# Order of copies, transposes and weight splits at the start and at the end of layer one

### What is the reference?

```python
D_MODEL, SEQ, A_HEADS, A_HEAD_DIM, KV_LORA, B_ROPE, CHUNK = 1024, 1024, 8, 64, 256, 64, 64
h = _rmsnorm(x, norm_a[l])
q, k, v, g = jnp.split(h @ w_in_a[l], [A_QK, 2 * A_QK, 2 * A_QK + A_WIDTH], axis=-1)
q = _rope(q.reshape(b, s, 2 * A_HEADS, A_HEAD_DIM), pos)
k = _rope(k.reshape(b, s, 2 * A_HEADS, A_HEAD_DIM), pos)
...
# _diff_core
s = jnp.einsum('bqhd,bkhd->bhqk', q, k) * (A_HEAD_DIM ** -0.5)
p = _masked_softmax(s, q_pos, k_pos).reshape(b, A_HEADS, 2, sq, -1)   # mask by chunks of 64 frames
a = p[:, :, 0] - lam * p[:, :, 1]
o = jnp.einsum('bhqk,bkhe->bqhe', a, v)
...
o = _rmsnorm(o, subln_a[l]) * (1.0 - lam_init)
o = o.reshape(b, s, A_WIDTH) * jax.nn.silu(g)
x = x + o @ w_out_a[l]
kv_a = _rmsnorm(x, norm_kv) @ w_dkv          # the latent and its rotary key
```

### Which lines change?

At the start (all roles but the sample's): work of tile 2 (its split and squares) and the split of head one's first weights leave step 0 and go behind the keys and queries of pair 0 in step 1; tile 3's split goes to the end of step 1. At the end (`fill`): the keys and queries of the last pair are turned at the end of step STEPS-1 instead of in step STEPS, and both its scores come first in step STEPS, ahead of the transposes of the probabilities; output tiles are turned and copied later by up to a step. Of the first four latent weights, two are split after each half of tile 0's residual addition, and the second four in tile 1's turn instead of at the end of tile 0's. The heads of output tile 2 are loaded before x of tile 1.

```diff
--- before.py
+++ after.py
@@ -427,9 +427,7 @@
-            if fill and t < 2:
-                return late_items(1) if t == 0 else range(0)
-            return late_items(t)
+            return range(0) if fill else late_items(t)
@@ -608,6 +606,8 @@
                 if fill:
...
                         load_item(n)
+                    sp.wait_ge(turned, at[("o", 0, 1)] + 1)
+                    load_heads(sp, 2, ORDER[2])
                 load_x1(1)
...
                 wait(sp, k_stored[0], 16 * own_before(STEPS - 1, 0))
@@ -626,7 +626,7 @@
                             load_item(n)
...
                         load_own(t)
-                    if t + 2 < N:
+                    if t + 2 < N and not (fill and t == 0):
                         sp.wait_ge(turned, at[("o", t, 1)] + 1)
...
                     if x1_rows(ORDER[t]) is not None:
@@ -684,11 +684,13 @@
                     pe.wait_ge(q_doubled, m + 1)
...
                         pe.wait_ge(masks_ready, 1)
-                    wait(pe, exp_done, 2 * m)
+                    wait(pe, exp_done, 2 * m - 1 if fill and m == STEPS - 1 else 2 * m)
                     if t == SAMPLE:
...
                     wait(pe, exp_done, 2 * m + 1)
+                elif fill and m == STEPS - 1:
+                    pe.wait_ge(exp_done, 2 * m)
                 for j, (bank, k0, n) in enumerate(role.score_chunks(t, 2 * mp if t != SAMPLE else 0)):
...
                     pe.matmul(out, qh[:, mp, :], km[:, mp, k0:k0 + n], start=True, stop=False)
@@ -956,33 +958,37 @@
                 elif proj:
...
                     project(c, range(0, first))
-                if mid:
+                ending = fill and c == STEPS
+                if mid and not ending:
                     turn_qk(c - 1)
-                if fill and c == STEPS:
-                    turn("o", 0, 1)
...
                     project(c, range(first, cut))
+                if ending:
+                    scores(c - 1, 0)
+                    scores(c - 1, 1)
                 if old:
                     turn_a(c - 2, 0)
-                if mid:
+                if ending:
+                    turn("o", 0, 1)
+                if mid and not ending:
                     scores(c - 1, 0)
...
                     scores(c - 1, 1)
+                if fill and c == STEPS + 1:
+                    turn("o", 1, 1)
                 if old and tile_of(c - 2) != SAMPLE:
...
                     project(c, range(cut, KC))
-                if mid and tile_of(c - 1) != SAMPLE and not short:
+                if mid and tile_of(c - 1) != SAMPLE and not short and not ending:
                     scores(c - 1, 1)
...
                     turn_a(c - 2, 1)
-                if fill and c == STEPS:
-                    turn("o", 1, 0)
-                if fill and c == STEPS + 1:
-                    turn("o", 1, 1)
+                if fill and c == STEPS - 1:
+                    turn_qk(c)
                 if old:
...
                     turn_a(c - 2, 2)
@@ -992,7 +998,8 @@
                     scores(c - 1, 1)
...
                     turn("o", 0, 0)
-                if fill and c == STEPS:
+                if ending:
+                    turn("o", 1, 0)
                     out(0, 0, range(KC))
...
                     out(1, 0, range(KC))
@@ -1106,6 +1113,9 @@
                     if t >= 1:
...
                         hi("x", t - 1, 1)
+                    if fill and t == 1:
+                        for n in late_items(1):
+                            split_item(n)
                     if lead:
...
                     if t + 1 < N and not (fill and t == 0):
@@ -1113,9 +1123,6 @@
                         hi("o", t + 1, 1)
...
                         act.wait_ge(gains_loaded, 16)
-                        if fill:
-                            for n in late_items(0):
-                                split_item(n)
                     if t >= 1:
...
                     for j in range(2):
@@ -1123,6 +1130,9 @@
                         act.wait_ge(added, 2 * t + j + 1)
...
                                        accum_out=x_ssq[:, t, j:j + 1]).then_inc(x_squared, 1)
+                        if fill and t == 0:
+                            for n in late_items(0)[2 * j:2 * j + 2]:
+                                split_item(n)
                     if lead and t >= 2:
...
                         behind(t)
@@ -1160,6 +1170,19 @@
                     dst = p1[:, 0:n]
...
                                ACT.Exp, bias=nmax[:, mp:mp + 1], accum_out=sums[:, m % 2, mp:mp + 1]).then_inc(exp_done, 1)
+
+            def queries_keys(m):
+                t = tile_of(m)
+                wait(act, qk_turned, m + 1)
+                wait(act, s_done, 2 * m)
+                for mp, (own, other) in enumerate(halves):
+                    act.activation(km[own, mp, t * P:(t + 1) * P], tr[own, P:2 * P], ACT.Copy)
+                    last = act.activation(qh[own, mp, :], tr[own, 0:P], ACT.Copy, scale=A_SCALE)
+                last.then_inc(qk_hi, 1)
+                act.wait_ge(qk_hi, m + 1)
+                for mp, (own, other) in enumerate(halves):
+                    last = act.activation(qh[other, mp, :], f32(qh[own, mp, :]), ACT.Copy)
+                last.then_inc(q_doubled, 1)
...
                 if tail:
@@ -1175,19 +1198,16 @@
                     if m % N in role.own_at:
...
                     act.activation(v[:, (m // N) % 2, t, :], pj[:, m % 2, 256:384], ACT.Copy, scale=r[:, m % N:m % N + 1]).then_inc(vg_read, 1)
-                    wait(act, qk_turned, m + 1)
-                    wait(act, s_done, 2 * m)
-                    for mp, (own, other) in enumerate(halves):
-                        act.activation(km[own, mp, t * P:(t + 1) * P], tr[own, P:2 * P], ACT.Copy)
-                        last = act.activation(qh[own, mp, :], tr[own, 0:P], ACT.Copy, scale=A_SCALE)
-                    last.then_inc(qk_hi, 1)
-                    act.wait_ge(qk_hi, m + 1)
-                    for mp, (own, other) in enumerate(halves):
-                        last = act.activation(qh[other, mp, :], f32(qh[own, mp, :]), ACT.Copy)
-                    last.then_inc(q_doubled, 1)
-                if fill and c == STEPS:
-                    hi("o", 0, 1)
-                if not role.sample:
+                    if fill and c == STEPS:
+                        hi("o", 0, 0)
+                    else:
+                        queries_keys(m)
+                if late and c == 1:
+                    split_x(2)
+                    square_x(2)
+                    for n in items_in(0):
+                        split_item(n)
+                elif late and c > 1:
                     prepare(c, proj)
...
                     act.wait_ge(lam_step, 2)
@@ -1195,19 +1215,28 @@
                         act.activation(lams[:, 2 + j:3 + j], lams[:, j:j + 1], ACT.Exp).then_inc(lam_exp, 1)
...
                     copy_aT(c - 2, 0)
+                    if fill and c == STEPS:
+                        hi("o", 0, 1)
+                    if fill and c == STEPS + 1:
+                        hi("o", 1, 1)
                     copy_aT(c - 2, 1)
...
                     copy_aT(c - 2, 2)
-                if c + 2 < N:
+                if fill and c == STEPS - 1:
+                    queries_keys(c)
+                if c + 2 < N and (role.sample or c > 1):
                     split_x(c + 2)
...
                     exps(c - 1, 1)
-                if fill and STEPS - 1 <= c <= STEPS + 1:
-                    hi(*(("o", 0, 0), ("o", 1, 0), ("o", 1, 1))[c - STEPS + 1])
+                if late and c == 1:
+                    prepare(c, proj)
+                    split_x(3)
+                if fill and c == STEPS:
+                    hi("o", 1, 0)
                 if c >= STEPS:
@@ -1433,6 +1465,15 @@
                 dve.tensor_reduce(nmax[:, mp:mp + 1], sc[:, ch[0][0]:ch[0][0] + len(ch), 0:ch[0][2]], AX.XY, ALU.max,
...
+            def queries_keys(m):
+                wait(dve, qk_hi, m + 1)
+                keys = slice(tile_of(m) * P, (tile_of(m) + 1) * P)
+                for mp, (own, other) in enumerate(halves):
+                    dve.scalar_tensor_tensor(out=ql[own, mp, :], in0=tr[own, 0:P], scalar=A_SCALE, in1=f32(qh[own, mp, :]),
+                                             op0=ALU.mult, op1=ALU.subtract)
+                    last = dve.tensor_tensor(km[other, mp, keys], tr[own, P:2 * P], f32(km[own, mp, keys]), ALU.subtract)
+                last.then_inc(qk_lo, 1)
+
             def step(c, proj, mid, old, tail):
...
                     m = c - 2
@@ -1447,17 +1488,16 @@
                                              in1=p0[:, m % 2, 0:n], op0=ALU.mult, op1=ALU.add).then_inc(a_ready, 1)
...
                     m, t = c - 1, tile_of(c - 1)
-                    wait(dve, qk_hi, m + 1)
-                    keys = slice(t * P, (t + 1) * P)
-                    for mp, (own, other) in enumerate(halves):
```

(31 more changed lines are left out.)

### What does the profiler show before the change?

How to read it: one execution, slowest core, us unless ns; L and a number is a source line. 1 busy time by engine, 2 the same in 40 slices (tenths; PEclk the granted TensorE clock), 3 DMA queues, 4 the chain that set the end, 5 groups by cost and what they waited for, 6 DMA issues and landing times. The chain is left out here.

```text
span 773.2 us, 12727 instructions; the slowest of 8 cores (637.7 to 773.2 us)
## 1 busy us (share of the span) xinstructions
PE 728.8 (94%) x4082; PEld 605.2 (78%) x4082; DVE 472.1 (61%) x1187; ACT 418.2 (54%) x1225; POOL 260.6 (34%) x547
## 2 busy tenths in 40 slices
PE   2599999999999999999999999999979899999986
PEld 1378888888888888888888888888868688888774
DVE  2478867776777677677767757776764633233331
ACT  3568755666566566656656656666564422222331
POOL 0145444334434343443444334444432011111210
PEclk9989999999999999999999999999989899999999
DMA  5844111111111111111111111111313852562530
GB/s 150 257 140 158 39 38 46 41 42 35 52 38 39 38 49 42 35 52 38 38 36 52 42 34 41 50 38 36 106 38 92 267 185 79 166 190 70 210 114 8
DMA packets 53931, 62.26 MB, mean 81 GB/s; under 512 B 6112, under 2 KB 35168, under 8 KB 53856
## 3 DMA queue, kind: packets, MB, share of 16 engines
q1 hardware_dynamic: 53472, 60.77, 25.8%
q10 hardware_dynamic: 384, 0.59, 0.2%
HBM read 55.28 MB, written 6.06 MB: 79 GB/s over the span
## 5 line engine op out<-in xcount | busy, mean ns | idle before, releaser
L111 PE MATMUL core_banks<-core_wide_h,core_a_store 128*128 128x512 f32 x512 | 215.6, 421 | 14.9 <-DVE core_wide_l L1236 13.5
L113 PE MATMUL core_banks<-core_wide_h,core_a_store 128*128 128x512 f32 x512 | 204.4, 399 | 0.0
L112 PE MATMUL core_banks<-core_wide_l,core_a_store 128*128 128x512 f32 x512 | 204.0, 398 | 0.0
L1161 ACT ACTIVATE core_a_p<-core_banks,core_a_nmax 128x256 f32<-128x256 f32 (+7 forms) x128 | 94.9, 743 | 74.5 <-DVE core_a_nmax L1433 71.1
L111 PEld LDWEIGHTS core_banks<-core_wide_h,core_a_store 128*128 128x128 f32 x512 | 98.3, 192 | 33.6 <-DVE core_a_store L1246 15.6
L113 PEld LDWEIGHTS core_banks<-core_wide_h,core_a_store 128*128 128x128 f32 x512 | 97.7, 191 | 23.2
L112 PEld LDWEIGHTS core_banks<-core_wide_l,core_a_store 128*128 128x128 f32 x512 | 98.4, 192 | 17.3
L1533 POOL TENSOR_TENSOR core_a_roped<-core_a_xcos,core_a_xsin 128x128 f32<-128x128 f32 x128 | 83.0, 667 | 72.3 <-DVE core_a_xsin L1482 72.3
L1147 ACT ACTIVATE core_a_aT<-core_banks 128x512 f32<-128x512 f32 (+2 forms) x96 | 47.3, 493 | 108.4 <-PE core_banks L715 108.3
L1433 DVE TENSOR_REDUCE core_a_nmax<-core_banks 128x1 f32<-128x256 f32 (+7 forms) x128 | 97.0, 758 | 4.4
L1541 POOL TENSOR_SCALAR core_a_c<-core_a_ssq,core_a_rinv 128x1 f32<-128x1 f32 x64 | 23.1, 361 | 166.0 <-ACT x_first L1168 166.0
(11 more groups left out here) (188 smaller groups left out, 1251.7 us busy)
## 6 DMA issues: line engine op xcount, KB each, us to landing
raw<-in_w_in_a SPq DMA_DIRECT2D x62, 256.0 KB, 2.7
core_uv<-in_x SPq DMA_DIRECT2D x8, 512.0 KB, 5.2
scratch_o<-core_a_og SPq DMA_DIRECT2D x64, 64.0 KB, 1.5
raw<-in_w_out_a SPq DMA_DIRECT2D x16, 256.0 KB, 3.7
core_uv<-scratch_o SPq DMA_DIRECT2D x8, 512.0 KB, 5.6
core_a_p<-in_x SPq DMA_DIRECT2D x8, 512.0 KB, 4.0
core_own_ring<-in_w_b SPq DMA_DIRECT2D x16, 256.0 KB, 6.2
core_w_out_b<-in_w_out_b SPq DMA_DIRECT2D x2, 2048.0 KB, 12.9
```

The lines of the kernel that those rows point to most:

```text
L111: pe.matmul(out, stat[0], mov[0], start=first, stop=False)
L112: pe.matmul(out, stat[0], mov[1], start=False, stop=False)
L113: return pe.matmul(out, stat[1], mov[0], start=False, stop=last)
L1161: act.activation(dst.rearrange("p (b n) -> p b n", b=len(ch)), sc[:, ch[0][0]:ch[0][0] + len(ch), 0:ch[0][2]], ACT.Exp, bias=nmax[:, mp:mp ...
```

### What were the times without the change?

| what | value |
|---|---|
| median of 3 runs | 776.11 us (774.7 to 776.16) |
| the profiled execution: its time | 775.34 us |
| the profiled execution: span of the slowest core | 773.2 us |
| spans of cores 0 to 7 | 637.7, 679.5, 764.3, 765.7, 773.2, 769.5, 768.0, 773.2 us |
| TensorE busy (core 7) | 728.8 us, 94% |
| VectorE, ScalarE, GpSimd busy | 61%, 54%, 34% |

### What did the forecast say?

TensorE was taken to bound the slowest cores (94% busy on the core profiled). Start 7, last pair 2.5 and first normed tile 3 sum to 12.5 us, taken as 11: 765 us, range 760.5 to 770.5.

### Faster or slower?

The kernel now needs 1.3% less time.

The changed kernel is 1.3% faster: the ratio to the kernel before is 0.9873, with a 95% interval of 0.9849 to 0.9897, so 766.1 us for 776.0. For the changed kernel the ratio rests on two runs, of 765.35 and 766.39 us, as in its other two, of 834 and 845 us, one die ran at a lower clock.

What follows compares the result with a forecast made beforehand.

Steps and rivals of the forecast that it cites:

- The start: First scores of the kernel: copies put first win 5 us of idle and about 2 us of clock, 7 us in all.
- The 5: Before the first scores: TensorE waits 5.77 us for key and query copies; 5 us of idle taken as won.
- The step that failed: Start: with the copies first, tile 2's split is still ready near 35 us, for the next projection.
- the 2 forecast: Behind the first pause: clock of 0.69 over 10 us, 3.1 us lost; a shorter pause should save about 2.
- The last pair: End of layer one: keys turned a step sooner, so the first output sums start some 2.5 us sooner, not 6.
- A pause of about 2 us: End of layer one: of two gaps, 2.00 and 1.95 us, a gap of about 2 us stays.
- the term sized too small: End of layer one: clock behind the two gaps, 0.52 for five microseconds, 2.4 us lost before the change.
- The feared cost: End of layer one: 1.8 us of copies come ahead of the exponential that the combine of pair 62 needs.
- The first normed tile: TensorE waits 3.25 us there, then clock 0.69; adding ahead of half the latent weights wins 2 us, and 1 of clock.
- The cut from 12.5 to 11 us: Sum of all gains: lowered because the gains at the end lean on transfers, DMA engines 81% busy from 610 to 620 us.
- The point that no core would be left behind: All cores within 10 us of the slowest have the same start, so none becomes the new limit.

### Why was the prediction right in its time and where its steps were off?

The measured time, 766.1 us, is 1.1 us from the forecast 765. The main cause is the one forecast: TensorE, which bounds the slowest cores, stood behind copies that waited in ScalarE's and VectorE's queues after work for later loads, and the new order shortens these waits; with them went most of the halved clock that followed. On cores 4 to 7 TensorE's stages became 11.3 us shorter: 4.1 at the start, 3.4 between pair 62's turned keys and the first output sums, 3.8 after them. With the start's part alone the kernel took 772.56 us (ratio 0.9952), with the end's part alone the ratio was 0.9909, so the end of layer one gives nearly two thirds.

The start was forecast at 7 us (5 of idle, 2 of clock) and gave 4.1. The 5 were right: from the first turned keys to the first scores it is 4.55 us for 9.59. The step that failed took the work of tile 2, put behind pair 0's copies, as done in time and free of cost. In the queues it and tile 3's work now stand ahead of pair 1's copies, and TensorE pauses for 2.0 to 2.6 us before pair 1's scores, a term that the sum had at nothing. The clock came back in part: core 7 had 0.69 over ten microseconds before, 3.1 us lost, and has 0.66 over five now, 1.7 us lost, so 1.4 us for the 2 forecast. TensorE's idle time behind the first scores grew by 2.2 us (mean of cores 4 to 7), more than the clock gave back, and the start's stage shows 0.9 us taken from the 5.0. Serving pair 1 first as well left the stage at 71.4 us (71.1 in the changed kernel) and moved a pause of 2.15 us to pair 2. Whether another share of this work between ScalarE and VectorE would end it was not tried.

The last pair was forecast at 2.5 us and gave 3.4. A pause of about 2 us for 3.95 was predicted to stay, which leaves some half a microsecond for the clock. Pauses did stay, 2.33 us, but the clock behind them is now 1.00 where it was 0.52. That was the term sized too small: with nothing but useless products in the pauses of the old order, this stage fell from 19.92 to 17.39 us, by 2.5. The shorter pauses (1.6 us) and the clock (2.5 us) do not simply add up to the 3.4, and what took the difference is not known. The feared cost, the last pair's copies ahead of the second exponential of pair 62, did not reach TensorE's path, but by little: the sum of that pair's maps was ready 0.06 us before its transposes followed the scores.

The first normed tile was forecast at 3 us and gave 3.8: 1.9 before it is turned, since VectorE adds the sums ahead of two of four latent weights, and 1.9 after it, with the clock at 1.00 for 0.69 on core 7 (on one of the four cores it still fell). TensorE's wait there is 0.9 to 2.8 us for 3.3 to 3.9. No wait of TensorE just behind it ended on the latent weights, though they are loaded later now.

The cut from 12.5 to 11 us for transfers at the end was no measured term, but it had a ground: the wait that is left at the first normed tile is set by the load of x. Where it took 4.1 us from issue to VectorE's first addition, TensorE waited 0.9 us; where it took 5.9, it waited 2.8, and the difference is 3.2 us on each of the four cores. Even so this place gave more than forecast, and it was the start that gave less. So part of the closeness is luck: the undershoot at the start, 2.9 us, and the overshoot at the end, 1.7 us, cancelled in part, and the cut took off about the rest. The point that no core would be left behind held: cores 2 and 3 ended at 758.1 and 761.5 us, core 5 at 762.4.

"TensorE: Matmul & The Clock Gate" of the Trainium skill, Part 1, says that a gate passes half or all of the clock pulses by how busy TensorE has been of late. The runs agree: filling the pauses, and nothing else, held the clock behind them at 1.00 (but for one pause of one core, which was filled only in part) and gave 4.4 us. Both levels show in the matmuls of 512 columns, which take 0.63 us at one and 0.40 us at the other.

### What carries over to other kernels?

Price a pause of the bounding engine twice, as the wait and as the slower clock behind it: at the end of layer one two pauses of 3.95 us in all cost another 2.5 us by the clock. Useless products of the right length in the pauses show this without touching a wait. When work is put behind a critical copy, look for the next critical copy it then stands before: here that cost a pause of 2.0 to 2.6 us. When the wait behind a chain of small steps is left over, look at what starts the chain: here it was a load of 4 to 6 us. Work out a stage's gain from start times within that stage and on several cores, as arrival of loads moved the first turned keys between 26 and 32 us from core to core and run to run.

### What was not expected of the hardware?

The pause that brings the slow clock has no one length in these traces: at the start of the changed kernel 2.62 us brought 0.66 on core 7 and 2.01 us left 1.00 on core 4, at its first normed tile 2.76 us left 1.00 on core 7, and 2.00 and 1.95 us with one group of transposes between them brought 0.52 in the kernel before.

Not every slower stretch came behind a pause of that core. With the end's part alone the granted clock of cores 4 to 7 was 0.81 from about 598 us on, for 15 us, on all four at once. It was so near the same place in kernels with other changes, and not in the kernel before or the changed one. What brings it is open.

A product of two f32 tiles of 128 columns took 0.22 us and left two records in the trace, a transpose of the same size 0.11 us and one. "FP8 and Floating Point Precision" of the Trainium skill, TensorE Precision Notes, gives a true f32 product four passes through the array. The trace agrees: the 512-column matmuls of the kernel's high and low parts start every 0.23 us, so 128 columns would be 0.06 (an estimate), and four of them 0.23.
